# The opening of a two-layer kernel: shift weights first and in halves, squares summed on VectorE, modulation by pairs of chunks

## The edit

The shift weights are stored by halves of the 1024 outputs and loaded ahead of x, in four pieces, with the first scale columns between them. Positions and the rear of the constants go from ScalarE's queue to the end of the opening's loads. VectorE adds up the eight squared chunks; TensorE then needs four one-column products, one for each 128 tokens, ScalarE takes the root of 4 columns, VectorE the reciprocal, and a product of ones with a diagonal spread returns it over 128 partitions. Shifts are taken out in two halves, scales in pairs of chunks, and the chunks are scaled and split in pairs as soon as their scale is there. VectorE instead of GpSimd makes quarters 0 to 2 of the first slab's low part. TensorE takes outputs 0 and 1 of the first slab together, chunk by chunk, then outputs 2 and 3. The diff, cut to its core:

```diff
+            def shift_piece(n):
+                i, first = n // 2, 4 * (n % 2)
+                sp.dma_start(w_shift[:, i, first:first + 4, :], d.w_shift[:, i, first:first + 4, :]).then_inc(w_shift_in[n], 16)
+
+            shift_piece(0)
+            shift_piece(1)
+            scale_column(0)
             sp.dma_start(m.xT[:, :, :], d.x).then_inc(x_in, 16)
-            for i in range(4):
-                sp.dma_start(w_shift[:, 2 * i:2 * i + 2, :], d.w_shift[:, 2 * i:2 * i + 2, :]).then_inc(w_shift_in[i], 16)
-            for n in range(4):
-                scale_column(n)
+            shift_piece(2)
+            scale_column(1)
+            shift_piece(3)
+            scale_column(2)
+            scale_column(3)
             slab_half(0, 0)
             for n in range(4, 8):
                 scale_column(n)
             slab_half(0, 1)
+            sp.dma_start(pos, d.positions.to_broadcast([P, T])).then_inc(pos_in, 16)
+            sp.dma_start(m.const[:, 2 * P:], d.const[:, 2 * P:]).then_inc(rest_in, 16)
...
-            pool_low(m, pool, 0, 0, (0,))
-            pool.wait_ge(h_split, DC)
-            pool_low(m, pool, 0, 0, (1, 2, 3))
+            pool.wait_ge(m.lows, 3)
+            pool_low(m, pool, 0, 0, (3,))
...
-            pe.wait_ge(const_in, 16)
-            for k in range(DC):
-                pe.wait_ge(squares_sem, k + 1)
-                mm = pe.matmul(m.bank[4][:, :], m.ones, work[:, k, :], start=(k == 0), stop=(k == DC - 1))
-            mm.then_inc(total, 1)
-            pe.wait_ge(c_widened, 1)
-            for k in range(DC):
-                if k % 2 == 0:
-                    pe.wait_ge(w_shift_in[k // 2], 16)
-                for i in range(2):
-                    mm = pe.matmul(m.bank[i][:, :], c_wide[:, k, :], w_shift[:, k, i * 512:(i + 1) * 512],
-                                   start=(k == 0), stop=(k == DC - 1))
-            mm.then_inc(shift_mm, 1)
-            pe.wait_ge(rel_widened, 1)
-            for i in range(SWA_HEADS):
+            def shift_half(i, first):
+                pe.wait_ge(w_shift_in[2 * i + first // 4], 16)
+                for k in range(first, first + 4):
+                    mm = pe.matmul(m.bank[2 + i][:, :], c_wide[:, k, :], w_shift[:, i, k, :], start=(k == 0), stop=(k == DC - 1))
+                if first == 4:
+                    mm.then_inc(shift_mm, 1)
+
+            def distances(i):
                 if i >= 3:
                     pe.wait_ge(dist_sb, i - 2)
                 pe.matmul(m.bank[5 + i % 3][:, 0:VEC], rel_wide[:, i, :], buckets, start=True, stop=True).then_inc(dist_mm, 1)
 
-            features(S_RQ, h, 0, None, r_turned, 0, h_split)
+            pe.wait_ge(c_widened, 1)
+            shift_half(0, 0)
+            shift_half(0, 4)
+            pe.wait_ge(rel_widened, 1)
+            for i in range(3):
+                distances(i)
+            shift_half(1, 0)
+            pe.wait_ge(const_in, 16)
+            pe.wait_ge(summed, 1)
+            for t in range(TT):
+                mm = pe.matmul(m.bank[0][:, t:t + 1], work[:, 0, t * P:(t + 1) * P], m.ones[:, 0:1], start=True, stop=True)
+            mm.then_inc(total, 1)
+            shift_half(1, 4)
+            pe.wait_ge(spread_ready, 1)
+            pe.matmul(m.bank[4][:, :], m.ones, scratch[:, 7, :], start=True, stop=True).then_inc(spread, 1)
+            for i in range(3, SWA_HEADS):
+                distances(i)
+
+            for k in range(DC):
+                pe.wait_ge(h_split, k + 1)
+                for j in range(2):
+                    if k == 0:
+                        pe.wait_ge(m.lows, split_number(S_RQ) + j + 1)
+                        if j == 0:
+                            pe.wait_ge(shift_mm, 2)
+                    at = slice((j * DC + k) * P, (j * DC + k + 1) * P)
+                    mm = three_passes(pe, m.bank[j][:, :], [m.high[:, 0, at], m.low[:, 0, at]],
+                                      [h[0][:, k, :], h[1][:, k, :]], k == 0, k == DC - 1)
+                    if k == DC - 1:
+                        mm.then_inc(m.products, 1)
+            for j in (2, 3):
+                pe.wait_ge(m.lows, split_number(S_RQ) + j + 1)
+                for k in range(DC):
+                    at = slice((j * DC + k) * P, (j * DC + k + 1) * P)
+                    mm = three_passes(pe, m.bank[j][:, :], [m.high[:, 0, at], m.low[:, 0, at]],
+                                      [h[0][:, k, :], h[1][:, k, :]], k == 0, k == DC - 1)
+                mm.then_inc(m.products, 1)
             features(S_RK, h, 0, None, r_turned, 4)
...
+            def distance_out(i):
+                act.wait_ge(dist_mm, i + 1)
+                act.activation(by_distance[i], m.bank[5 + i % 3][:, 0:VEC], ACT.Copy).then_inc(dist_sb, 1)
+
+            def chunk_high(k):
+                act.wait_ge(scaled, k + 1)
+                act.activation(h[0][:, k, :], work[:, k, :], ACT.Identity, bias=m.mod[:, k:k + 1]).then_inc(rounded, 1)
+
             act.wait_ge(cols_in, 16)
             act.activation(c_wide, bcast(c_cols[:, :], 2, P), ACT.Silu).then_inc(c_widened, 1)
-            act.wait_ge(x_in, 16)
-            for k in range(DC):
-                act.activation(work[:, k, :], m.xT[:, k, :], ACT.Square).then_inc(squares_sem, 1)
             act.wait_ge(c_in, 16)
             act.activation(c_act, c_row, ACT.Silu).then_inc(c_ready, 1)
             act.wait_ge(rel_in, 32)
             act.wait_ge(c_ready, 1)
             act.activation(rel_wide, bcast(rel[:, :], 2, P), ACT.Copy).then_inc(rel_widened, 1)
+            act.wait_ge(x_in, 16)
+            for k in range(DC):
+                act.activation(work[:, k, :], m.xT[:, k, :], ACT.Square).then_inc(squares_sem, 1)
+            for i in range(3):
+                distance_out(i)
             act.wait_ge(constants, 1)
             act.wait_ge(total, 1)
-            act.activation(rstd, m.bank[4][:, :], ACT.Sqrt, bias=m.eps[:, :], scale=1.0 / D).then_inc(root, 1)
-            for i in range(SWA_HEADS):
-                act.wait_ge(dist_mm, i + 1)
-                act.activation(by_distance[i], m.bank[5 + i % 3][:, 0:VEC], ACT.Copy).then_inc(dist_sb, 1)
-            for j in range(2):
-                act_high(m, act, 0, j, 0)
-            for k in range(DC):
-                act.wait_ge(scaled, k + 1)
-                act.activation(h[0][:, k, :], work[:, k, :], ACT.Identity, bias=m.mod[:, k:k + 1]).then_inc(rounded, 1)
+            act.activation(col_std, m.bank[0][:, 0:TT], ACT.Sqrt, bias=m.eps[:, :], scale=1.0 / D).then_inc(root, 1)
+            act_high(m, act, 0, 0, 0)
+            distance_out(3)
+            act_high(m, act, 0, 1, 0)
+            distance_out(4)
+            distance_out(5)
+            chunk_high(0)
+            distance_out(6)
+            distance_out(7)
+            for k in range(1, DC):
+                chunk_high(k)
             for j in (2, 3):
...
-                                         in1=rstd, op0=ALU.mult, op1=ALU.mult).then_inc(scaled, 1)
+                                         in1=m.bank[4][:, :], op0=ALU.mult, op1=ALU.mult).then_inc(scaled, 1)
+
+            def shift_out(i):
+                dve.wait_ge(shift_mm, i + 1)
+                own_columns = junk[:, 0:512].rearrange("p (f n) -> p f n", n=P)
+                chain(dve.tensor_tensor(own_columns, m.bank[2 + i][:, :].rearrange("p (f n) -> p f n", n=P),
+                                        bcast(m.ident, 1, 4), ALU.mult))
+                chain(dve.tensor_reduce(m.raw[:, 4 * i:4 * i + 4], own_columns, AX.X, ALU.add))
+                chain(dve.tensor_tensor(m.mod[:, 4 * i:4 * i + 4], m.raw[:, 4 * i:4 * i + 4], m.b_ada[:, 4 * i:4 * i + 4], ALU.add))
+
+            def scale_of(n):
+                at = slice(8 + n, 10 + n)
+                chain(dve.tensor_tensor(m.mod[:, at], m.raw[:, at], m.b_ada[:, at], ALU.add))
+                chain(dve.scalar_tensor_tensor(out=m.scale[:, 0, n:n + 2], in0=m.mod[:, at], scalar=1.0,
+                                               in1=m.vec[:, 0, n:n + 2], op0=ALU.add, op1=ALU.mult))
+
+            def first_low(j):
+                w = SLAB // 4
+                dve.wait_ge(m.highs, j + 1)
+                dve.tensor_tensor(m.low[:, 0, j * w:(j + 1) * w], m.half_slab[:, j // 2, (j % 2) * w:(j % 2 + 1) * w],
+                                  m.high[:, 0, j * w:(j + 1) * w].bitcast(F32), ALU.subtract).then_inc(m.lows, 1)
 
...
+            dve.wait_ge(c_ready, 1)
+            dot(0)
+            for k in range(1, DC):
+                dve.wait_ge(squares_sem, k + 1)
+                chain(dve.tensor_tensor(work[:, 0, :], work[:, 0, :], work[:, k, :], ALU.add))
+            dve.sem_inc(summed, 1)
+            dve.wait_ge(const_in, 16)
+            dve.wait_ge(small_in, 32)
+            shift_out(0)
+            dot(1)
+            scale_of(0)
             dve.wait_ge(root, 1)
-            chain(dve.reciprocal(rstd, rstd))
-            dve.wait_ge(c_ready, 1)
-            for n in range(4):
```

(65 more changed lines are left out.)

## What the kernel has to compute

```python
mod = (jnp.dot(jax.nn.silu(c), w_ada[l]) + b_ada[l])[:, None, :]
sh1, sc1, g1, sh2, sc2, g2 = jnp.split(mod, 6, axis=-1)
h = rmsnorm(x, norm_mix[l]) * (1.0 + sc1) + sh1
proj = jnp.dot(h, w_in[l])
rq, rk, rv, rg, dq, dk, dv, gate_r, gate_d = jnp.split(proj, list(IN_OFFSETS), axis=-1)
rq = apply_rope(rq.reshape(B, S, RET_HEADS, RET_DK), positions)
rk = apply_rope(rk.reshape(B, S, RET_HEADS, RET_DK), positions)
...
```

## Where the time went without the edit

| what | value |
|---|---|
| time, median of 3 runs | 2862.92 us (2860.42 to 2865.39) |
| the profiled execution's own time | 2866.79 us |
| its span | 2865.0 us |
| TensorE matmul busy | 2721.6 us (95%) |
| VectorE busy | 2074.3 us (72%) |
| ScalarE busy | 1376.3 us (48%) |
| GpSimd busy | 955.3 us (33%) |
| mean granted TensorE clock | 0.974 |

### Profiler output for the unedited kernel

The page is one execution under the profiler, slowest core; times in us unless marked ns, Lnnn a source line. Parts: engine busy times, 40 slices in busy tenths (PEclk is TensorE's granted clock), DMA queues, the critical chain, the costliest instruction groups (busy, mean ns, idle before and its releaser), DMA issues. The chain is left out here.

```text
span 2865.0 us, 35826 instructions
## 1 busy us (share of the span) xinstructions
PE 2721.6 (95%) x13903; PEld 2389.2 (83%) x13903; DVE 2074.3 (72%) x2776; ACT 1376.3 (48%) x1849; POOL 955.3 (33%) x496
## 2 busy tenths in 40 slices
PE   6999998896999999998888799999999999999999
PEld 3768876585888888874766689999999999999999
DVE  5466654466898888860564789998888778888884
ACT  3232124523777777750342334468787633333332
POOL 1425442141222222210220347623333334444430
PEclk9999999997999999999889899999999999999999
DMA  7327331114999999984310325579999999999993
GB/s 265 104 103 251 117 101 47 47 59 174 346 376 387 387 362 357 360 308 201 136 44 6 120 94 175 195 265 347 350 349 350 360 359 364 381 362 374 374 350 112
DMA packets 173996, 703.44 MB, mean 246 GB/s; under 512 B 24928, under 2 KB 52224, under 8 KB 140032
## 3 DMA queue, kind: packets, MB, share of 16 engines
q1 hardware_dynamic: 90432, 459.49, 43.9%
q0 software_dynamic: 47232, 142.66, 13.4%
q10 hardware_dynamic: 36160, 98.97, 9.3%
HBM read 657.50 MB, written 72.88 MB: 255 GB/s over the span
## 5 line engine op out<-in xcount | busy, mean ns | idle before, releaser
L134 PE MATMUL psum<-h_high,pe_high 128*128 128x384 f32 (+1 forms) x1664 | 570.7, 343 | 21.7 <-DVE h_low L2426 17.1
L135 PE MATMUL psum<-h_low,pe_high 128*128 128x384 f32 (+1 forms) x1664 | 564.5, 339 | 0.0
L136 PE MATMUL psum<-h_high,pe_low 128*128 128x384 f32 (+1 forms) x1664 | 564.5, 339 | 0.0
L2165 ACT ACTIVATE pe_high<-ring 128x1024 fp32r<-128x1024 f32 x272 | 287.2, 1056 | 329.5 <-PE psum L136 326.0
L2289 DVE TENSOR_TENSOR pe_low<-ring,pe_high 128x1024 fp32r<-128x1024 f32 x216 | 264.3, 1225 | 191.7 <-ACT pe_high L2165 189.0
L128 POOL TENSOR_TENSOR mx_slab_low<-mx_half_slab,mx_slab_high 128x1024 fp32r<-128x1024 f32 x88 | 226.5, 2576 | 410.6 <-ACT mx_slab_high L119 399.1
L134 PEld LDWEIGHTS psum<-h_high,pe_high 128*128 128x128 f32 x1664 | 313.7, 189 | 27.8 <-POOL pe_low L2043 17.9
L1362 DVE TENSOR_TENSOR slab_low_moe<-half_slab_moe,slab_high_moe 128x2048 fp32r<-128x2048 f32 x126 | 285.6, 2288 | 51.7 <-ACT slab_high_moe L1311 51.7
L136 PEld LDWEIGHTS psum<-h_high,pe_low 128*128 128x128 f32 x1664 | 313.2, 188 | 5.3
L135 PEld LDWEIGHTS psum<-h_low,pe_high 128*128 128x128 f32 x1664 | 313.7, 189 | 4.7
L2054 POOL DMA_INDIRECT pe_rows<-in_v_rows,pe_place x128 | 204.5, 1597 | 257.5 <-DVE pe_sums L2396 221.9
(11 more groups left out here) (458 smaller groups left out, 5925.7 us busy)
## 6 DMA issues: line engine op xcount, KB each, us to landing
half_slab_moe<-in_weights SPq DMA_DIRECT2D x128, 1024.0 KB, 7.5
ring<-in_weights SPq DMA_DIRECT2D x162, 512.0 KB, 5.6
hT<-in_weights SPq DMA_DIRECT2D x64, 1024.0 KB, 7.4
ring<-in_v_rows SPq DMA_DIRECT2D x128, 512.0 KB, 7.4
mx_half_slab<-in_weights SPq DMA_DIRECT2D x44, 1024.0 KB, 5.1
gates_rows<-pe_table ACTq DMA_DIRECT2D x12, 2048.0 KB, 10.8
pe_gt<-gates_rows ACTq DMA_DIRECT2D x16, 1536.0 KB, 22.9
gelu_rows<-pe_gl ACTq DMA_DIRECT2D x30, 768.0 KB, 5.9
```

Of the source, the lines that this page charges most:

```text
L134: pe.matmul(out, w[0], x[0], start=start, stop=False)
L135: pe.matmul(out, w[0], x[1], start=False, stop=False)
L136: return pe.matmul(out, w[1], x[0], start=False, stop=stop)
L2165: act.activation(high[:, g % RING, :], raw[:, g % RING, :], ACT.Copy).then_inc(highs, 1)
```

## A guess before measuring

The prediction took the kernel as bound by TensorE, with VectorE setting the opening; an earlier chunk chain and two products nearly done instead of one start the second slab 7.5 us earlier, giving 2855.5 us, range 2850 to 2862.

## On the chip

New time over old: 0.9969, so close to no change.

The changed kernel takes 2855.8 us (median of 10 runs, 2850.16 to 2861.79) against 2865.11 us for the kernel before, timed again beside it (10 runs, 2860.42 to 2868.45). The ratio is 0.9969 with a 95% interval of 0.9960 to 0.9977, so it is 6.6 to 11.5 us faster. The profiled execution took 2855.36 us, its span is 2853.6 us, and the mean granted TensorE clock is 0.974 as before.

The account below looks back on a forecast made before the run.

Parts of the forecast that it names:

- the change is worth what it brings forward the end of the first slab: First slab's four products: ending them earlier is the whole gain if nothing else becomes late; second slab 7.5 us earlier.
- VectorE sets the opening: Opening: VectorE loses the 3.35 us reciprocal, gains seven additions, the spreading and low parts; last chunk split at 54.5, before 57.5.
- two products run along with the chunks instead of one: First slab on TensorE: two products nearly done at the last chunk, ending at 57 instead of 65.6 us, the slab at 68.
- the sums of squares done at 25 us: Opening, VectorE: x lands near 17 us, seven additions of about 0.75 us each follow, sums done at 25.
- first scale: Opening: the first pair's scale is ready at 32 us.
- last low part: First slab's chunks on VectorE: the last chunk is split at 54.5 us, before 57.5.
- second slab: TensorE behind the first slab: the second slab begins at 69 instead of 76.5 us, 7.5 us earlier.
- the second slab would wait about 1 us for the rotation: Second slab's begin: rotation tables come at about 64 instead of 70 us, so it waits near 1 us.
- matmuls that trickle and stay at the slower pace: Some 72 matmuls of outputs 2, 3 and next slab at 0.43 us, not 0.23: costs 14 us, 2870 us; slower 0.06.

## Review

### Why the prediction was right, and where its sum was off

The main cause: the products of the first slab (24 matmuls for each of its four outputs) end earlier, for two reasons that are worth more together than apart. VectorE's chain, its nearly unbroken row of work up to the last chunk, begins at 18.3 instead of 24.2 us, so the last chunk's low part ends 4.8 us earlier (52.65 instead of 57.48 us); and from that point TensorE reaches the retention scores, the first product behind the second slab, in 35.9 instead of 40.9 us, because two products instead of three remain and none of them waits for GpSimd. Together the scores start 9.8 us earlier (88.56 instead of 98.35 us), and the time falls by 9.3 us (2865.1 to 2855.8).

- That the change is worth what it brings forward the end of the first slab, since TensorE is full from there on: right. In all kernels tried, the shift of the scores (1.9 to 9.8 us) and the shift of the time by the ratio (2.0 to 8.9 us) agree within 1.5 us; each shift by the ratio is itself known to within some 2.6 us.
- That VectorE sets the opening: right, as long as TensorE gets two outputs a chunk and the other engines' order allows it. With VectorE's dots moved into its waits and nothing else changed, 2.4 us were gained: it then waited 2.34 us for ScalarE, and TensorE 1.59 us for GpSimd.
- That two products run along with the chunks instead of one: right, and it gains by the rest of the change. Put back to one output after the other, the changed kernel loses 6.1 us of its 9.8. The two outputs together in the kernel before gain only 1.9 us, for two reasons: the first product came 2.0 us later, because GpSimd's second quarter held up VectorE, and behind it the chunks come so close together that TensorE has no gap to fill (it was busy without a break from 50.79 us).
- The size was off mainly in one term, the sums of squares done at 25 us. They were done at 23.4: x landed at 17 us as forecast, and seven additions took 5.05 us (forecast some 5.25), but the forecast left 2.75 us between the two, and it was 1.2 us, because ScalarE had the rest of its early work behind it and began the squares at once, at 17.15 us. That is 1.6 us of the 2.3 by which the second slab began early; how the other 0.7 us came about was not taken apart. Every later step of the sum came out 1 to 2.3 us early: first scale at 31.0 (forecast 32), last low part at 52.65 (54.5), second slab at 66.70 (69). The scores came 9.8 us earlier, where the forecast had 7.5. That the forecast time of 2855.5 us lies so near the measured 2855.8 is in part luck: the kernel before, timed again, is at 2865.1 and not 2862.9 us, and two errors of about 2 us cancel.
- That the second slab would wait about 1 us for the rotation: right, 0.77 us.
- The way in which it could have been slower, matmuls that trickle and stay at the slower pace: it is real, but struck only where the trickle is thin. With two outputs a chunk the granted clock was 0.76 and 0.72 during the chunks and 1.00 (the 2.4 GHz level) from 52 us on, so outputs 2 and 3 ran at 0.23 us from start to start. With the changed kernel put back to one output a chunk it was 0.50 (1.2 GHz) until 58 us, which cost about 2.4 us beyond the added product.

Of the parts in the change's name, by what was lost without them at the scores: the loads' order 6.25 us, of which 3.8 us came only from VectorE's first dot waiting for a column that then came at 22.2 us; with x first and the additions ahead of that dot, 2.4 us remain, mostly a wait of 2.25 us for the root, which stands behind shift products that came 3.3 us later. The order by pairs of chunks: 2.7 us, though it starts TensorE 11 us earlier. It covers two waits of VectorE (1.13 and 0.61 us), and the rest is within the scatter between profiles; but without it TensorE had no gap from its first product at 45.3 us, so that late start had become a limit too, and which of the two cost the 2.7 us stays open. The low part on VectorE was not put back by itself; that GpSimd's work slows some of VectorE's is shown below. The squares' sum on VectorE was not put back by itself either, so how much of the earlier begin it brings alone stays open.

### What to carry to other kernels

Find the last instruction on which the bound engine depends, and count what that engine still owes behind it: an earlier first start is worth little while the other engine's chain sets the end (11 us later cost 2.7), an earlier last chunk and less owed behind it are worth their full time. An engine that trickles behind another can do twice the work in the same gaps at no cost, and keeps its clock up by it, but only if there are gaps. When the loads are put in another order, look at what the first instruction of each engine's program waits for; one wait there moves the whole chain, whatever the loads behind it do.

### What the runs showed of the hardware

Some instructions of VectorE and GpSimd's subtractions shut each other out for whole instructions. An addition of 128 x 16 elements took 2.07 us when it began (44.04 us) within GpSimd's subtraction of a quarter: it ended at 46.1 with it. With the dots moved earlier and nothing else changed, it ran ahead of GpSimd's work and took 0.17 us. GpSimd's subtraction took 3.33 us where it began under a dot of VectorE (42.66 to 43.89 us), and 2.34 us in the kernel with the dots earlier, where VectorE stood still as it began. The kernel before:

```profile
42.75 3.33 POOL L128 TENSOR_TENSOR mx_slab_low<-mx_half_slab,mx_slab_high 128x1024 fp32r<-128x1024 f32 x1 [42.29 <-ACT mx_slab_high L119]
44.04 2.07 DVE L817 TENSOR_TENSOR mod<-mod_raw,b_ada 128x16 f32<-128x16 f32 x1
```

Not every instruction of VectorE is held up. While GpSimd made four quarters of the second slab, VectorE's rotation product that reads an accumulator bank (psum) took 0.69 us, as it does elsewhere, and the addition of the same size whose two inputs lie in SBUF, the on-chip buffers outside the accumulator, took 2.88 us; right behind GpSimd's work, at 81.47 us, that addition took 0.69. The kernel before again:

```profile
71.07 10.38 POOL L128 TENSOR_TENSOR mx_slab_low<-mx_half_slab,mx_slab_high 128x1024 fp32r<-128x1024 f32 x4 [5.96 <-ACT mx_slab_high L119]
74.18 0.69 DVE L723 TENSOR_TENSOR mx_twist<-psum,mx_rot_pair 128x512 f32<-128x512 f32 x1
76.31 2.88 DVE L726 TENSOR_TENSOR mx_region<-mx_twist 128x512 f32<-128x512 f32 x1
```

The scalar operations of the angles are held up too: in the kernel before, three of them overlap GpSimd's three quarters, and in the changed kernel one of them overlaps the one quarter that is left (VectorE's timeline, before and then after).

```profile
60.35 2.50 DVE L829 TENSOR_SCALAR mx_scratch<-mx_scratch 128x512 f32<-128x512 f32 x1
62.89 2.50 DVE L830 TENSOR_SCALAR mx_scratch<-mx_scratch 128x512 f32<-128x512 f32 x1
```

```profile
54.44 2.50 DVE L915 TENSOR_SCALAR mx_scratch<-mx_scratch,const 128x512 f32<-128x512 f32 x1
56.98 0.43 DVE L916 TENSOR_SCALAR mx_scratch<-mx_scratch 128x512 f32<-128x512 f32 x1
57.44 0.43 DVE L917 TENSOR_SCALAR mx_scratch<-mx_scratch 128x512 f32<-128x512 f32 x1
```

The same instruction takes 0.43 us without GpSimd and 2.50 us with it. The Trainium skill, "SBUF — State Buffer", section "Who interferes with whom", says that the two engines share one pair of ports, that an operation on VectorE with two inputs in SBUF, or in a mode that uses both ports, contends for it with GpSimd, and that whoever issues first holds the pair for the whole instruction while the other is blocked fully. The traces agree for operations with two inputs: 2.07 against 0.17 us, and 2.88 against 0.69. They agree for the scalar operations too, 2.50 against 0.43 us, if those run in such a mode, which no run shows.

TensorE's granted clock depended here on how thin the trickle was. In the changed kernel put back to one output a chunk, with waits of 0.15 to 0.96 us between the first groups of three or six matmuls and then of 4.78 and 3.13 us, it stayed at 0.50 from 34 us until just before 58 us. With two outputs it rose within that stretch, the first time at 39.6 us, where the matmuls went from 0.43 to 0.23 us apart; behind a wait of 3.47 us they went 0.43 us apart again from 46.6 to 49.6 us. In the kernel before, whose chunks follow each other without such gaps, one output a chunk was enough: its matmuls went from 0.43 to 0.23 us apart near 54.6 us.
